# Expert gathers of a two-layer decoder kernel: the small gathers are issued first, the row sums are placed later and closer together, and a background job beside them takes larger steps

## The chip, the cores and the metric

One core of one Trainium2 chip. The metric is the device time of one execution of the whole program in microseconds (us); the median of three runs is compared. Below, PE is TensorE (PEld its weight loads), DVE is VectorE, ACT is ScalarE, POOL is GpSimd, and SP is the engine that issues most DMAs.

## The reference, cut to what matters

The program is a two-layer decoder trunk over 512 tokens of width 1024: three token mixers, cross attention, then a retrieval over 16,384 single-neuron experts (PEER), each with a residual, and a last norm. The change touches the PEER part only:

```
q = (h @ wq).reshape(bsz, length, PEER_HEADS, 2, PEER_DH)
s = jnp.einsum('blhpd,hpkd->blhpk', q, keys)
s_top, i_top = lax.top_k(s, 16)
...                                   # best 16 of the 256 sums per head: idx; gates = softmax(best)
u = u_tab[ii]                         # 128 experts per token (8 heads x 16)
act = gelu(einsum('bthkd,btd->bthk', u, hh)) * gg
vv = v_tab[ii]
y = einsum('bthk,bthkd->btd', act, vv)
```

## The kernel before, in words

`experts_stage` does this part, once per layer. It doesn't gather for most tokens. It multiplies every token with all of `peer_u` (the dots, `dots_of`), takes the gelu, stores it by expert in DRAM (`gelu_of_dots`), builds for tokens 64 to 511 a dense table of gates, and in a second pass multiplies all of `peer_v` with gelu times gate. That second pass, the **sums**, has 128 tiles (n = 0 to 127), each of 128 experts. Every float32 product is made of three matmuls with operands split in a high and a low part. For a tile:

- SP loads `v` (512 KB, `load_v`), as soon as DVE has made the low part of `v` two tiles before; in tiles 0, 4, 8, ... it first loads `act` and `gate` for four tiles (896 KB each, L1767 and L1768). SP issues strictly in this order.
- DVE multiplies `act` by `gate` (L2098, 448 columns), ACT makes the high part of `v` (L1945) when PE has ended tile n-2, and that of `act` (L1947); DVE makes the low parts `vl` (L2100) and `al` (L2102). This is `high_v` and `low_v`.
- PE runs 24 matmuls of 448 columns (`sums_of`, L1882), with all sums kept in PSUM over the 128 tiles.

Tokens 0 to 63 (the **few**) are done by gathers. Their 128 experts are split in two halves, spread over 128 partitions, so there are `HS` = 64 slots. For slot c, POOL gathers 128 dots of 4 bytes into column c of `pick_d` (L1835) and 128 rows of `peer_v`, 4 KB each, into `rows[c % 3]` (L1836). DVE's `join(c)` multiplies the column of dots by the gates of the few (L2060, 128x1) and adds row times weight to `acc` (L2066, 128x1024; L2063 for c = 0). Only three `rows` buffers exist, so POOL gathers slot c when `join(c-3)` is done. Where the joins stand among the 128 tiles is written out by hand, after `low_v(n)`:

```
for c in range(HS):
    joins.setdefault(JOIN0 + c * 7 // 4, []).append(c)
```

In layer 0, DVE and ACT also compute the tables of the next layer's S5 mixer during the sums (`TableWork`). It is a list of steps with hand-set costs, `SMALL` = 1 or `WIDE` = 8 (128x2048 elements); `advance` runs steps until the share of the tile is used up, and what is used too much is owed:

```
elif 24 <= n < 108:
    owed = advance(second, WIDE - 3 * SMALL, owed)
```

`second` has 233 units of cost; the last 64 are four `combine`, each two 128x2048 operations for one WIDE step (L897, L898) and one for the next (L900). The finished tables (7.4 MB) are stored by SP in tiles 104, 109, 114 and 119. The few's dots, gates and the stored dots are all there when POOL starts to gather, right after the last dots have been stored, at tile 1 or so of the sums.

Of the kernel before, what the change touches and what calls it, by code (L numbers as in the profile page):

```python
# [48 lines left out]
ALU = mybir.AluOpType  # L49
# [795 lines left out]
SMALL, WIDE, PACE = 1, 8, 10  # L845


def advance(steps, share, owed=0):

    owed += share  # L850
    while owed > 0:
        cost = next(steps, None)
        if cost is None:
            return 0
        owed -= cost
    return owed
# [798 lines left out]
def experts_stage(nc, m, io, l, h_hi, h_lo, val, idx, sc, few, u, below, picks, gates_dram, dots_dram, psum):  # L1655
# [8 lines left out]
    NBT, NH = N // BT, N // HT  # L1664
    HS = SLOTS // 2
    NG = 3
    JOIN0 = 10
    KEY0, CH0, LIST0, HOT0, V0 = 2, 7, 17, 45, 122
    hkk = [P, PH, TOPK, TOPK]
    wide = [P, G, P, Q]  # L1670
    with ExitStack() as ctx, stage(nc, "u_hi", "u_lo", "dot_mm", "gelu_done", "dots_out0", "dots_out1",
# [63 lines left out]
        pick, pick_w, pick_d, token = picks  # L1735
        every_v = io["peer_v"].rearrange("r p d -> (r p) d")
        every_dot = dots_dram.rearrange("n p (t a) -> (n p t) a", a=1)
        rows_here = lambda c: 32 * (l * len(range(c % NG, HS, NG)) + c // NG + 1)
        joins = {}
        for c in range(HS):  # L1740
            joins.setdefault(JOIN0 + c * 7 // 4, []).append(c)
        fw = lambda t: t[:].rearrange("p k e -> p (k e)")
        dot_bank = lambda n: psum[:, n % 2, :]
        list_bank = lambda tb: psum[:, 6 + tb % 2, :]
        with nc.Block() as block:
# [62 lines left out]
            @block.gpsimd  # L1808
            def _(pool):
                def sums(tb):  # L1810
                    v4 = val[:, tb].rearrange("p (h s) k -> p h s k", s=2)
                    left = v4[:, :, 0, :].rearrange("p h (a b) -> p h a b", b=1).broadcast_to(hkk)
                    right = v4[:, :, 1, :].rearrange("p h (a b) -> p h a b", a=1).broadcast_to(hkk)
                    pool.tensor_tensor(cand[tb % 2][:].rearrange("p h (a b) -> p h a b", b=TOPK), left, right, ALU.add).then_inc(s["sums_ready"], 1)

                pool.wait_ge(s["keys_chosen"], 1)
                sums(0)
                sums(1)
                for tb in range(TB):
                    for i in range(2):  # L1820
                        pool.wait_ge(s["marked"], 2 * tb + i + 1)
                        index = idxf[tb % 2][:, :, i, :].rearrange("p h (c k) -> p h c k", k=1).broadcast_to(hkk)
                        pool.tensor_tensor(hot[tb % 2][i][:], hot[tb % 2][i][:], index, ALU.mult).then_inc(s["numbered"], 1)
                    if tb + 2 < TB:
                        sums(tb + 2)

                pool.wait_ge(s["spread"], 32)
                pool.wait_ge(s["dot_mm"], PK)
                for c in range(2):
                    pool.wait_ge(gate_out[c], 16 * (NH // 2))  # L1830
                    pool.wait_ge(dots_out[c], 16 * (PK // 2))
                for c in range(HS):
                    if c >= NG:
                        pool.wait_ge(s["joined"], c - NG + 1)
                    pool.indirect_dma_start(pick_d[:, c:c + 1], None, every_dot, bass.IndirectOffsetOnAxis(ap=pick[:, 1, c:c + 1], axis=0)).then_inc(m.rows_picked[c % NG], 16)  # L1835
                    pool.indirect_dma_start(rows[c % NG][:], None, every_v, bass.IndirectOffsetOnAxis(ap=pick[:, 0, c:c + 1], axis=0)).then_inc(m.rows_picked[c % NG], 16)  # L1836

            @block.tensor
# [144 lines left out]
            def _(v):  # L1983
# [58 lines left out]
                def pick_few():  # L2042
# [9 lines left out]
                    st.settle()  # L2052
                    v.engine_nop().then_inc(s["picked"], 1)

                def join(c):
                    if c == 0:
                        v.wait_ge(s["spread"], 32)
                    v.wait_ge(m.rows_picked[c % NG], rows_here(c))
                    d = pick_d[:, c:c + 1]
                    v.tensor_tensor(d, d, pick_w[:, c:c + 1], ALU.mult).then_inc(s["weighed_few"], 1)  # L2060
                    v.wait_ge(s["weighed_few"], c + 1)
                    if c == 0:
                        v.tensor_scalar(acc[:], rows[0][:], pick_d[:, 0:1], None, ALU.mult).then_inc(s["joined"], 1)  # L2063
                    else:
                        v.wait_ge(s["joined"], c)
                        v.scalar_tensor_tensor(acc[:], rows[c % NG][:], pick_d[:, c:c + 1], acc[:], ALU.mult, ALU.add).then_inc(s["joined"], 1)  # L2066
# [25 lines left out]
                def low_v(n):  # L2092
                    p, g, r = n % 2, n // GE, n % GE
                    if r == 0:
                        v.wait_ge(g_in[g % 2], 16 * (g // 2 + 1))
                        v.wait_ge(d_in[g % 2], 16 * (g // 2 + 1))
                    x = act[g % 2][:, r, :].rearrange("p (c t) -> p c t", t=HT)
                    v.tensor_tensor(x, x, gate[g % 2][:, :, r, :], ALU.mult).then_inc(s["gated"], 1)  # L2098
                    v.wait_ge(s["v_hi"], n + 1)
                    v.tensor_tensor(vl[p][:], vv[p][:], vh[p][:].bitcast(F32), ALU.subtract).then_inc(s["v_lo"], 1)  # L2100
                    v.wait_ge(s["act_hi"], n + 1)
                    v.tensor_tensor(al[p][:], act[g % 2][:, r, :], ah[p][:].bitcast(F32), ALU.subtract).then_inc(s["act_lo"], 1)  # L2102
# [40 lines left out]
                if work is not None:  # L2143
                    first, second, owed = work.angles(v), work.powers_and_phases(v), 0
                for n in range(2, PK):
                    low_v(n)
                    if work is not None:
                        if 6 <= n < 20:
                            advance(first, WIDE)
                        elif 24 <= n < 108:  # L2150
                            owed = advance(second, WIDE - 3 * SMALL, owed)
                        elif n == 108:
                            advance(second, 1000)
                            work.last(v)
                    for c in joins.get(n, ()):
                        join(c)
                for half in range(2):
# [266 lines left out]
def trunk(nc, io):  # L2424
    m = Resident()
    m.X = nc.alloc_sbuf_tensor("X", [P, TB, D], F32)
    m.ident = nc.alloc_sbuf_tensor("ident", [P, P], F32)
    m.perm = nc.alloc_sbuf_tensor("perm", [P, P], F32)
    m.ones = nc.alloc_sbuf_tensor("ones", [P, P], F32)
    m.one_col = nc.alloc_sbuf_tensor("one_col", [P, 2 * HC - 1], F32)  # L2430
    m.cols = nc.alloc_sbuf_tensor("cols", [P, 3], F32)
    m.sin = nc.alloc_sbuf_tensor("sin", [P, T], F32)
    m.cos = nc.alloc_sbuf_tensor("cos", [P, T], F32)
    m.lb_all = nc.alloc_sbuf_tensor("lb_all", [P, L, H], F32)
    m.small = nc.alloc_sbuf_tensor("small", [P, L, NSMALL], F32)
    psum = nc.alloc_psum_tensor("psum", [P, 8, 512], F32)
    _pool[:] = [nc.alloc_semaphore(f"stage_sem{i}") for i in range(75)]
    m.rows_picked = [nc.alloc_semaphore(f"rows_picked{i}") for i in range(3)]
    m.memory_in = nc.alloc_semaphore("memory_in")
    m.memory_dram = nc.dram_tensor("keys_and_values_of_memory", (L, P, KD * MEM + MB * D), F32, kind="Internal").ap()  # L2440
    m.tables_dram = nc.dram_tensor("tables_at_rest", (L, P, 3 * G5 * N5 + G5 * (2 * J5 + 1) * C5), F32, kind="Internal").ap()
    m.u_in = [nc.alloc_semaphore(f"u_in{r}") for r in range(RING)]
    m.gates_in = [nc.alloc_semaphore(f"gates_in{i}") for i in range(3)]
    m.rest_dram = nc.dram_tensor("gates_at_rest", (6, P, 4 * T), F32, kind="Internal").ap()
    m.weights_in = [[nc.alloc_semaphore(f"weights_in{i}{p}") for p in range(2)] for i in range(2)]
    m.gates_dram = nc.dram_tensor("gates_by_token", (T // 32, P, P * 32), F32, kind="Internal").ap()
    m.dots_dram = nc.dram_tensor("gelu_of_dots", (PK, P, T), F32, kind="Internal").ap()
    memory_layers(nc, m, io, psum)
    for l in range(L):
        sm = m.small[:, l, :]  # L2450
        mixer_layer(nc, m, io, l, sm, psum)
        cross_layer(nc, m, io, l, sm, psum)
        expert_layer(nc, m, io, l, sm, psum)
    final_stage(nc, m, io)
# [80 lines left out]
```

## Time and profile before

| | |
|---|---|
| runs | 5116.41, 5097.4, 5102.61 us; median 5102.61 |
| the profiled execution | 5116.41 us, of which the span of instructions is 5114.7 us |
| PE busy | 4700.7 us (92%), mean granted clock 0.961 |
| DVE / ACT / POOL busy | 2729.9 us (53%) / 1747.2 us (34%) / 478.7 us (9%) |
| sums of layer 0 | 1994 to 2655 us of the span |
| sums of layer 1 | 4454 to 5095 us of the span |

Times in the rows are microseconds from the start of the span. A group "A <- B: x, y, z" of waits says that A waited for B x us in total, y times, at most z us. A clock of 1.00 is 2.4 GHz, one of 0.50 is 1.2 GHz. A matmul's record overlaps that of the next, so PE's duration per matmul (0.36 us) is longer than its pace (0.21 us).

### The profile page before, as it was taken

To read this page: it belongs to the slowest core of one execution; us is meant where nothing else is said; L and a number is where in the kernel's file an instruction comes from. 1 tells how busy PE (TensorE), PEld (TensorE's weight loads), DVE (VectorE), ACT (ScalarE), POOL (GpSimd) and SP (SyncE) were. 2 spreads that over 40 slices of the span, in tenths; PEclk is the share of its full clock that TensorE was granted. 3 is DMA by queue.
4 is the path that set the end of the run, shared out by engine and by line. 5 is a ranking of instruction groups with operands and counts; after the bars stand their busy time and mean duration, and the time that the engine had idled before them with its cause. 6 is when DMAs were issued, how large, how long until landed. Compare 5 with 4: busy or idle time off the path is not lost. (4 is left out here: it accounts for less than half of the span.)

```text
span 5114.7 us, 57498 instructions
## 1 busy us (share of the span) xinstructions
PE 4700.7 (92%) x23144; PEld 3955.0 (77%) x23144; DVE 2729.9 (53%) x4469; ACT 1747.2 (34%) x2141; POOL 478.7 (9%) x332
## 2 busy tenths in 40 slices
PE   5799689889999999999989977887999999999998
PEld 4577667667888888988978765675788888889997
DVE  6422544337975533787652145443698554256665
ACT  3322332323335543333332232322333555223333
POOL 0000210000300000222200011000021000012220
PEclk9899888989999999999999988999999999999999
DMA  4323023212446555777852211320244566578785
GB/s 174 154 83 131 22 78 134 95 58 71 143 142 206 205 197 193 259 248 252 286 192 99 99 70 68 116 107 32 79 146 143 190 206 209 176 238 264 253 265 188
DMA packets 339048, 801.64 MB, mean 157 GB/s; under 512 B 25441, under 2 KB 202465, under 8 KB 319841
## 3 DMA queue, kind: packets, MB, share of 16 engines
q1 hardware_dynamic: 316256, 730.79, 42.3%
q0 software_dynamic: 22528, 67.19, 3.9%
q8 instruction: 184, 3.01, 0.2%
q14 instruction: 80, 0.65, 0.0%
HBM read 633.17 MB, written 159.91 MB: 155 GB/s over the span
## 5 line engine op out<-in xcount | busy, mean ns | idle before, releaser
L1882 PE MATMUL psum<-al,vh 128*128 128x448 f32 x2048 | 757.2, 370 | 22.9 <-DVE al L2102 22.6
L1882 PE MATMUL psum<-ah,vl 128*128 128x448 f32 x2048 | 755.3, 369 | 0.0
L1882 PE MATMUL psum<-ah,vh 128*128 128x448 f32 x2048 | 755.1, 369 | 0.0
L1989 DVE TENSOR_TENSOR ul<-u,uh 128x1024 fp32r<-128x1024 f32 x256 | 364.5, 1425 | 613.1 <-ACT uh L1914 610.9
L306 DVE TENSOR_TENSOR w_lo<-w,w_hi 128x1024 fp32r<-128x1024 f32 x200 | 244.3, 1225 | 743.2 <-ACT w_hi L301 741.8
L1945 ACT CAST vh<-v 128x1024 fp32r<-128x1024 f32 x256 | 269.1, 1051 | 852.7 <-PE psum L1882 642.8
L2100 DVE TENSOR_TENSOR vl<-v,vh 128x1024 fp32r<-128x1024 f32 x256 | 313.8, 1226 | 419.7 <-ACT vh L1945 392.5
L1848 PE MATMUL psum<-h_lo,uh 128*128 128x512 f32 x2048 | 517.4, 395 | 13.8 <-DVE ul L1989 13.8
L1848 PE MATMUL psum<-h_hi,ul 128*128 128x512 f32 x2048 | 507.5, 390 | 0.0
L1848 PE MATMUL psum<-h_hi,uh 128*128 128x512 f32 x2048 | 505.8, 389 | 0.0
L1848 PEld LDWEIGHTS psum<-h_lo,uh 128*128 128x128 f32 x2048 | 380.9, 189 | 93.0 <-DVE ul L1989 16.3
L1848 PEld LDWEIGHTS psum<-h_hi,ul 128*128 128x128 f32 x2048 | 385.4, 188 | 81.5
L1848 PEld LDWEIGHTS psum<-h_hi,uh 128*128 128x128 f32 x2048 | 384.4, 188 | 79.9
L1882 PEld LDWEIGHTS psum<-al,vh 128*128 128x128 f32 x2048 | 386.8, 189 | 66.0 <-DVE vl L2100 26.9
L1882 PEld LDWEIGHTS psum<-ah,vh 128*128 128x128 f32 x2048 | 386.7, 189 | 37.0
L1882 PEld LDWEIGHTS psum<-ah,vl 128*128 128x128 f32 x2048 | 386.9, 189 | 36.8
L1920 ACT ACTIVATE ge<-psum 128x512 f32<-128x512 f32 x256 | 153.2, 598 | 746.1 <-PE psum L1848 745.9
L1835 POOL DMA_INDIRECT pick_d<-gelu_of_dots,pick x128 | 137.6, 1075 | 1939.9 <-DMA gelu_of_dots<-ge 1092.3
L1914 ACT CAST uh<-u 128x1024 fp32r<-128x1024 f32 x256 | 266.2, 1041 | 96.0 <-DMA u<-in_peer_u 94.7
L301 ACT CAST w_hi<-w 128x1024 fp32r<-128x1024 f32 x200 | 209.7, 1052 | 185.2 <-PE psum L289 171.3
L280 PE MATMUL psum<-hT_lo,w_hi 128*128 128x512 f32 x960 | 248.5, 400 | 14.8 <-DVE w_lo L306 10.6
L280 PE MATMUL psum<-hT_hi,w_lo 128*128 128x512 f32 x960 | 241.3, 393 | 0.0
(436 smaller groups left out, 6754.2 us busy)
## 6 DMA issues: line engine op xcount, KB each, us to landing
u<-in_peer_u SPq DMA_DIRECT2D x256, 512.0 KB, 3.8
v<-in_peer_v SPq DMA_DIRECT2D x256, 512.0 KB
gelu_of_dots<-ge SPq DMA_DIRECT2D x256, 256.0 KB, 2.1
gates_by_token<-held SPq DMA_DIRECT2D x28, 2048.0 KB, 7.5
act<-gelu_of_dots SPq DMA_DIRECT2D x64, 896.0 KB
gate<-gates_by_token SPq DMA_DIRECT2D x64, 896.0 KB
w<-in_w_fm SPq DMA_DIRECT2D x12, 2048.0 KB, 7.9
w<-in_w_gate SPq DMA_DIRECT2D x12, 2048.0 KB, 7.9
```

The lines of the kernel that those rows point to most:

```text
L280: mm = matmul(self.ps[:, q, 0:self.N], w[:, k, :], a[:, k, 0:self.N], start=(x == 0 and k == 0), stop=(x == 2 and k == KD - 1))
L301: a.copy(self.shaped(self.hi[q % 2]), self.unit_of(p, q)).then_inc(self.s["hi_done"], 1)
L306: v.tensor_tensor(self.shaped(self.lo[q % 2]), self.unit_of(p, q), self.shaped(self.hi[q % 2]).bitcast(F32), ALU.subtract).then_inc(self.s ...
L1835: pool.indirect_dma_start(pick_d[:, c:c + 1], None, every_dot, bass.IndirectOffsetOnAxis(ap=pick[:, 1, c:c + 1], axis=0)).then_inc(m.rows_ ...
L1848: mm = nc.tensor.matmul(dot_bank(n), w[r][:, k, :], h[:, k, :], start=(x == 0 and k == 0), stop=(x == 2 and k == KD - 1))
L1882: mm = nc.tensor.matmul(psum[:, k, 0:N], w[p][:, k * P:(k + 1) * P], q[p][:], start=(n == 0 and x == 0), stop=(n == PK - 1 and x == 2))
L1914: a.copy(fw(uh[r]), u[r][:]).then_inc(s["u_hi"], 1)
L1920: a.activation(ge[n % 2][:], dot_bank(n), ACT.Gelu_apprx_tanh).then_inc(s["gelu_done"], 1)
L1945: a.copy(vh[p][:], vv[p][:]).then_inc(s["v_hi"], 1)
L1989: v.tensor_tensor(fw(ul[r]), u[r][:], fw(uh[r]).bitcast(F32), ALU.subtract).then_inc(s["u_lo"], 1)
L2100: v.tensor_tensor(vl[p][:], vv[p][:], vh[p][:].bitcast(F32), ALU.subtract).then_inc(s["v_lo"], 1)
```

## The change: what it does

The 64 gathers of dots are issued before all gathers of rows, on a semaphore of their own, with no wait between them. The 64 multiplications of one column become one multiplication of 64 columns (`weigh_few`), once, ahead of the first join. The joins start in tile 36 in place of 10, at one in 11/8 tiles in place of one in 7/4; the last one is in tile 122 in place of 120. The table work of layer 0 gets 6 units per tile in place of 5.

```
-    JOIN0 = 10
+    JOIN0 = 36
...
-        rows_here = lambda c: 32 * (l * len(range(c % NG, HS, NG)) + c // NG + 1)
+        rows_here = lambda c: 16 * (l * len(range(c % NG, HS, NG)) + c // NG + 1)
...
-            joins.setdefault(JOIN0 + c * 7 // 4, []).append(c)
+            joins.setdefault(JOIN0 + c * 11 // 8, []).append(c)
...
                 for c in range(HS):
+                    pool.indirect_dma_start(pick_d[:, c:c + 1], None, every_dot, bass.IndirectOffsetOnAxis(ap=pick[:, 1, c:c + 1], axis=0)).then_inc(m.dots_picked, 16)
+                for c in range(HS):
                     if c >= NG:
                         pool.wait_ge(s["joined"], c - NG + 1)
-                    pool.indirect_dma_start(pick_d[:, c:c + 1], None, every_dot, bass.IndirectOffsetOnAxis(ap=pick[:, 1, c:c + 1], axis=0)).then_inc(m.rows_picked[c % NG], 16)
                     pool.indirect_dma_start(rows[c % NG][:], None, every_v, bass.IndirectOffsetOnAxis(ap=pick[:, 0, c:c + 1], axis=0)).then_inc(m.rows_picked[c % NG], 16)
...
+                def weigh_few():
+                    v.wait_ge(s["spread"], 32)
+                    v.wait_ge(m.dots_picked, 16 * HS * (l + 1))
+                    v.tensor_tensor(pick_d[:], pick_d[:], pick_w[:], ALU.mult).then_inc(s["weighed_few"], 1)
+                    v.wait_ge(s["weighed_few"], 1)
+
                 def join(c):
-                    if c == 0:
-                        v.wait_ge(s["spread"], 32)
                     v.wait_ge(m.rows_picked[c % NG], rows_here(c))
-                    d = pick_d[:, c:c + 1]
-                    v.tensor_tensor(d, d, pick_w[:, c:c + 1], ALU.mult).then_inc(s["weighed_few"], 1)
-                    v.wait_ge(s["weighed_few"], c + 1)
...
-                            owed = advance(second, WIDE - 3 * SMALL, owed)
+                            owed = advance(second, WIDE - 2 * SMALL, owed)
...
+                    if n == JOIN0 - 1:
+                        weigh_few()
                     for c in joins.get(n, ()):
                         join(c)
...
+    m.dots_picked = nc.alloc_semaphore("dots_picked")
```

## Rows read from the trace of the kernel before

**Rows 1.** The page's costliest groups: the first matmul group of the sums.
```profile
L1882 PE MATMUL psum<-al,vh 128*128 128x448 f32 x2048 | 757.2, 370 | 22.9 <-DVE al L2102 22.6
```

**Rows 2.** Busy time by stretch: both sums; columns PE, PEld, DVE, ACT, POOL, clock, DMA, GB/s.
```profile
1994.00:2655.00 661.00, 641.59 (x3087) 582.59 (x3086) 449.54 (x633) 203.42 (x266) 138.54 (x128) 0.99 0.77 252
4454.00:5095.00 641.00, 637.51 (x3090) 579.50 (x3090) 382.72 (x515) 193.65 (x257) 133.32 (x128) 1.00 0.76 246
```

**Rows 3.** Waits, layer 0's sums, 1980 to 2660 us, of the weight loads.
```profile
PEld psum L1882 <- DVE vl L2100: 23.5, 12, 4.6
```

**Rows 4.** Waits of the weight loads, 2265 to 2355 us (tiles 55 to 70 of layer 0).
```profile
PEld psum L1882 <- DVE vl L2100: 8.4, 4, 4.6
```

**Rows 5.** Waits of the weight loads, 2555 to 2625 us (tiles 111 to 123 of layer 0).
```profile
PEld psum L1882 <- DVE vl L2100: 8.8, 3, 4.2
```

**Rows 6.** Waits of the weight loads, 2014 to 2022 us (tile 4 of layer 0).
```profile
PEld psum L1882 <- DVE vl L2100: 1.1, 1, 1.1
```

**Rows 7.** Timelines of ACT (first row) and DVE, 4486 to 4493 us, tiles 7 and 8 of layer 1.
```profile
4488.98 1.05 ACT L1945 CAST vh<-v 128x1024 fp32r<-128x1024 f32 x1 [3.45 <-PE psum L1882]
...
4486.78 0.62 DVE L2098 TENSOR_TENSOR act<-act,gate 128x448 f32<-128x448 f32 x1
...
4491.20 0.62 DVE L2102 TENSOR_TENSOR al<-act,ah 128x448 fp32r<-128x448 f32 x1
4491.74 0.62 DVE L2098 TENSOR_TENSOR act<-act,gate 128x448 f32<-128x448 f32 x1
```

**Rows 8.** Busy time by stretch, columns as Rows 2: behind the two longest stalls of the sums.
```profile
2291.20:2296.40 5.20, 5.20 (x14) 4.63 (x15) 5.13 (x6) 0.56 (x1) 0.54 (x1) 0.50 0.87 279
...
4477.30:4480.90 3.60, 3.60 (x11) 3.21 (x12) 2.51 (x4) 0.57 (x1) 0.00 (x0) 0.53 0.76 184
```

**Rows 9.** Timeline of POOL, 4456 to 4516 us, start of layer 1's gathers.
```profile
4457.93 0.99 POOL L1835 DMA_INDIRECT pick_d<-gelu_of_dots,pick  x1 [546.31 <-DMA gelu_of_dots<-ge]
...
4464.38 0.95 POOL L1836 DMA_INDIRECT rows<-in_peer_v,pick  x1 [0.30 <-issue]
4507.83 1.08 POOL L1835 DMA_INDIRECT pick_d<-gelu_of_dots,pick  x1 [42.50 <-DVE acc L2063]
```

**Rows 10.** DMA queues, 4458 to 4473 us: packets, MB, share of the 16 engines' time.
```profile
q1 hardware_dynamic: 2806, 3.58, 72.0%
q0 software_dynamic: 528, 1.57, 27.9%
```

**Rows 11.** Timelines of DVE and PEld, 4466 to 4486 us, tile 4 of layer 1.
```profile
4472.97 0.63 DVE L2098 TENSOR_TENSOR act<-act,gate 128x448 f32<-128x448 f32 x1 [5.86 <-DMA gate<-gates_by_token]
...
4477.18 0.19 PEld L1882 LDWEIGHTS psum<-al,vh 128*128 128x128 f32 x1 [3.47 <-DVE vl L2100]
```

**Rows 12.** Timeline of DVE, 2331 to 2352 us, tiles 67 to 69 of layer 0.
```profile
2337.71 2.28 DVE L897 TENSOR_TENSOR gb<-bc,zr 128x2048 f32<-128x2048 f32 x1
...
2342.22 0.16 DVE L2060 TENSOR_TENSOR pick_d<-pick_d,pick_w 128x1 f32<-128x1 f32 x1
2342.42 1.28 DVE L2066 SCALAR_TENSOR_TENSOR acc<-rows,pick_d,acc 128x1024 f32<-128x1024 f32 x1
2343.62 0.62 DVE L2098 TENSOR_TENSOR act<-act,gate 128x448 f32<-128x448 f32 x1
...
2345.82 0.62 DVE L2098 TENSOR_TENSOR act<-act,gate 128x448 f32<-128x448 f32 x1
...
2348.03 2.28 DVE L900 TENSOR_TENSOR gb<-gb,half 128x2048 f32<-128x2048 f32 x1
```

**Rows 13.** Timeline of DVE, 2600 to 2612 us, tile 120 of layer 0.
```profile
2605.84 0.63 DVE L2098 TENSOR_TENSOR act<-act,gate 128x448 f32<-128x448 f32 x1 [5.07 <-DMA gate<-gates_by_token]
```

**Rows 14.** Waits of DVE, 4610 to 5060 us (tiles 32 to 122 of layer 1).
```profile
DVE act L2098 <- DMA gate<-gates_by_token: 12.7, 12, 2.0
```

**Rows 15.** DMA queue of POOL, 4635 to 4725 us, columns as Rows 10.
```profile
q0 software_dynamic: 1760, 5.25, 19.0%
```

**Rows 16.** Busy time by stretch, columns as Rows 2: layer 0 while tables are stored.
```profile
2570.00:2585.00 15.00, 15.00 (x75) 13.62 (x74) 6.04 (x8) 3.14 (x5) 3.33 (x4) 1.00 1.04 376
```

## The prediction, on record before the run

> **What bounds the kernel now.** I read the page's groups first, for what the engine that does the sums waits for; then the stretches of the two sums; then the waits of the weight loads, stretch by stretch; then the timelines at the places found. PE is the bound of this stage: its matmuls wait 22.9 us in both layers together, all of it for DVE's `al` [rows 1]. PE is busy in nearly all of both stretches, 641.6 of 661 us and 637.5 of 641 us [rows 2]. So the change can win little: the stalls of PE and what its clock loses behind them. It can lose more, since DVE (450 of 661 us in layer 0) and the DMA engines (0.77 and 0.76) have room, but not without end [rows 2].
>
> The pace of a tile is 4.96 us, from one `act` product to the next [rows 7]. Within it the order is this: ACT starts `vh` at 4488.98, when PE has ended the tile two before and begins the one before; `al` ends at 4491.82 [rows 7]. PE wants it at 4488.98 + 4.96 = 4493.94. So what makes a tile late is hidden up to about 2 us; beyond that PE stalls.
>
> In layer 0 the weight loads wait 23.5 us [rows 3], in three places: 8.4 us at tiles 57 to 68, where table work and joins overfill DVE [rows 4]; 8.8 us at tiles 112, 116 and 120, where table stores crowd the loads of `act` and `gate` [rows 5]; and the start, with 1.1 us at tile 4 [rows 6] and one stall at tile 2. Layer 1 has one that counts: 3.47 us at tile 4, where DVE waited 5.86 us for `gate` [rows 11].
>
> The clock adds to it. Behind the stall at tile 58 PE was granted 0.50 for 5.2 us, and behind that of layer 1's tile 4 0.53 for 3.6 us [rows 8]: 2.6 and 1.7 us of work lost. I call this a dip.
>
> **The change part by part.**
>
> *Dots first, rows later.* The first six gathers run from 4457.93 to 4465.3, and the next only at 4507.8, when join 0 is done [rows 9]. In the 15 us from 4458 the DMA engines are full (72.0 + 27.9%), and 27.9% of them, 4.2 us, is POOL's queue: three row gathers of 1.57 MB in all, 1.4 us each [rows 10]. They lie ahead of the `gate` load for tile 4. After the change only dots go there, some 14 in that time, of 512 bytes each. The `gate` lands 4.2 us earlier, against a stall of 3.3 to 3.5 us [rows 11]: the stall goes, and its dip with it. Layer 1: -3.3 - 1.7 = -5.0 us. Layer 0: its 1.1 us at tile 4 [rows 6] goes to 0.2: -0.9 us. The stall at tile 2 comes before the rows flow and stays. If POOL's traffic took nothing from the loads, the term would be 0; it can't be more than the two stalls and two dips, -8 us.
>
> The Trainium skill (DMA: Bandwidth & Descriptors, Issuing engines are not separate DMA queues) says that DMAs of SP and POOL run on the same 16 engines and interleave; by its full rate of 436 GB/s (Anatomy of one DMA) the 1.57 MB would be an estimated 3.6 us in place of 4.2, and the stall would go all the same. The trace agrees on the sharing: the two shares fill the time together.
>
> The 64 gathers of dots cost POOL 1.08 + 0.30 us each [rows 9], 89 us in a row, 18 tiles. They need to be there at tile 35, and the first rows at 36; both are, by 15 tiles. POOL has nothing else to do. If this cover were gone, DVE would wait in tile 35; it would take gathers of 2.7 us each. The three row gathers then stand together at about tile 20; they replace gathers that stood there singly, and I give them nothing.
>
> *One multiplication.* A join takes 2342.22 to 2343.62 = 1.40 us, without the small product 1.20 [rows 12]. 64 x 0.20 = 13 us of DVE per layer, all under PE except where DVE is overfull, and there it is in the next term. `weigh_few` is one short instruction in place of 64.
>
> *Denser joins and larger steps, on DVE, layer 0.* From [rows 12]: a tile without extras takes DVE 2.20 us (2343.62 to 2345.82), a `combine` pair 4.51 (2337.71 to 2342.22), its third operation 2.3. The list's first 169 units come before the first pair. At 5 per tile that is tile 24 + 33.8, so 57; at 6, tile 24 + 28.2, so 52. Before, in tiles 57 to 67: 11 x 2.20 + 7 joins x 1.40 + 4 x 4.51 + 3 x 2.3 + 1.8 of small products = 60.8 us, against 11 x 4.96 = 54.6: 6.2 over. After, the same lies in tiles 52 to 60, with joins in 52, 53, 55, 56, 58, 59, 60: 9 x 2.20 + 7 x 1.20 + 18.0 + 6.9 + 0.4 = 53.5, against 44.6: 8.9 over. That is 2.7 us more stall (before, 6.2 over showed as 8.4 [rows 4]). If the steps stayed at 5 per tile, the term would be nearly 0. At most it adds the whole 8.9. The dip behind it was 2.6 us; more stalls close together make it 2.6 to 5.2: I take +1.3. Term: +4.0. In tiles 24 to 35 there are no joins, so 6 units fit.
>
> *Denser joins on the DMA engines.* Each join sends off one row gather. Before, 64 joins in 110 tiles, 2.3 per group of four tiles; after, 8 in 11, 2.9. While tables are stored in layer 0 the DMA engines are full (1.04) [rows 16], and a gather costs PE what it takes, 1.4 us. With the last row gather before behind tile 115 and after behind tile 118, the window ahead of tile 116 gets one more and that ahead of tile 120 two more: 3 x 1.4 = +4.2. Tile 120 waited 5.07 us for `gate` already [rows 13]; longer stalls, longer dips: +1.5. Term: +5.7. If the loads won against the gathers it is 0, if all are hit twice it is 11.
>
> In between the engines are not full. Row gathers are 19.0% of 90 us there, 5.25 MB, so 10 gathers of 1.7 us [rows 15]. Before, DVE waited for `gate` 12 times in tiles 32 to 122, at most 2.0 us [rows 14], just what is hidden. 0.6 gathers more per group make the load of `act` and `gate` 1.0 us later, in 21 groups per layer. Ends: 0 if it is all hidden, 21 us per layer if nothing is. Since most groups have their 2 us unused and only some are at the edge, I take 3 us per layer: +6.
>
> *The end.* The last join moves from tile 120 to 122 of 128, and the fold of `acc` waits for loads of tile 127 anyway: 0. If these last five tiles did not cover it, it would cost one join, 1.2 us.
>
> *Sum.* -5.0 - 0.9 + 4.0 + 5.7 + 6.0 = +9.8 us. On the profiled execution's own 5116.4 us this makes 5126. That execution is the slowest of the three, 13.8 us over the median, so against the median 5102.6 I forecast 5112 us.
>
> **The rivals.**
>
> *A, slower: the row gathers starve the dense half.* Place: the `gate` and `act` loads of tiles 40 to 120 in both layers. For it: `gate` waits reach 2.0 us already [rows 14], and after the change three gathers fall in nearly every group of four tiles. Against it: the share of 0.76 [rows 2] leaves a quarter of the time free, and a wait in one group gives the next more lead. Price: with nothing hidden 42 us in place of 6, so 5148. It passes +0.5% when the mean loss per group passes 0.5 us (42 groups x 0.5 = 21, and 3.8 from the other terms). The Trainium skill's rule named above speaks for this rival: more traffic from POOL is taken out of SP's loads.
>
> *B, it is all hidden.* The margin of 2 us swallows the denser gathers, and the start still wins: -5.9 + 4.0 + about 2 = 0, 5103 us. For it: none of layer 1's 12 waits there went past the 2 us that are hidden [rows 14].
>
> *C, faster.* Early relief in both layers, DVE's stretch better through the shorter joins, and the end not worse: -5.9 - 2, so 5095. To pass -0.5%, 25.5 us, nearly all stalls (23.5 + 3.5) and the dips (4.3 in [rows 8], perhaps twice that in all) would have to go, and I see causes for a quarter of them only.
>
> *D, DVE is overfilled more than worked out.* With dips through the whole of tiles 52 to 61, the 4.0 becomes about 15: 5123.
>
> *E, the change doesn't do what it says.* The row gathers could be late for their joins: three buffers give a gather 3 x 11/8 tiles, 20 us, and one took 1.4 to 1.7 us of the DMA engines [rows 10, 15]. DVE would then wait in `join`. Price, if half the joins waited 1 us: 64 us less what is hidden, about 5130. Little speaks for it.
>
> **How the numbers follow.** Forecast (+3 to +18 us): 0.46. B (-5 to +3): 0.27. C: 0.08. D: 0.07. A: 0.10. E: 0.02. A measurement of this kernel can tell about 0.5%, 25.5 us, from no change: the three runs of before alone are 19 us apart. Faster by more than that takes the part of C that I can't account for: 0.03. Slower: A nearly whole, E and a tail of D: 0.13. Within: 0.84. The predicted time is the likeliest case's, 5112. Range: down to a little under C, 5090, up to halfway into A, 5137.
>
> **What would show it.** In the profile after: POOL's first 64 instructions are dots, 85 to 90 us long; in layer 1 no stall at tile 4 and no clock of 0.5 behind it; stalls at tiles 52 to 61 in place of 57 to 68 in layer 0, 10 to 12 us; waits for `gate` at tiles 116 and 120 of layer 0 longer by 1.4 and 2.8 us; DVE's waits for `gate` in layer 1's dense half more in number, PE's loss there 1 to 5 us. Wrong would make it: losses at most groups of four tiles (A), a wait of DVE for `rows` (E), or a start that still stalls because `v`, not `gate`, ends last there.

## The result, and the profile of the changed kernel

The changed kernel took 5226.45 us (median of 4 runs, 5225.32 to 5232.09) against 5101.28 us (5097.4 to 5116.41) before: 125 us more, ratio 1.0242 (95% interval 1.022 to 1.0264). The forecast was 5112, the range 5090 to 5137. The profiled execution took 5233.75 us, its span 5232.0, at a mean granted clock of 0.949 (0.961 before).

The page's groups of the sums' matmuls, answering to [rows 1]; behind the bar: busy time, mean ns of one, idle time ahead of them:

```profile
L1883 PE MATMUL psum<-al,vh 128*128 128x448 f32 x2048 | 761.6, 372 | 99.4 <-issue 42.0
L1883 PE MATMUL psum<-ah,vl 128*128 128x448 f32 x2048 | 758.2, 370 | 17.9 <-issue 17.9
L1883 PE MATMUL psum<-ah,vh 128*128 128x448 f32 x2048 | 757.6, 370 | 16.6 <-issue 16.6
```

The idle time went from 22.9 to 99.4 us, and much of it is now put down to "issue", that is, to nothing the profile can name. Two such waits, of both layers together, stand in the list of waits (us in total, times, longest):

```profile
ACT vh L1946 <- remote: 145.8, 6, 53.1
DVE vl L2102 <- issue: 137.3, 8, 52.3
```

Where it happens is seen in busy time by stretch, columns as in [rows 2]: both sums, then three pieces of the start of layer 0's.

```profile
1994.00:2725.00 731.00, 654.78 (x3110) 592.79 (x3108) 442.02 (x575) 203.61 (x266) 138.82 (x128) 0.94 0.70 227
4516.00:5213.00 697.00, 639.07 (x3100) 585.15 (x3099) 373.23 (x453) 194.84 (x257) 130.97 (x128) 0.95 0.71 226
2000.00:2033.00 33.00, 25.39 (x108) 22.69 (x107) 9.21 (x12) 7.66 (x10) 25.21 (x25) 0.87 0.60 195
2033.00:2083.00 50.00, 6.64 (x15) 3.44 (x13) 1.34 (x2) 1.51 (x2) 37.97 (x40) 0.53 0.13 29
2083.00:2100.00 17.00, 12.26 (x40) 10.25 (x41) 7.66 (x21) 3.27 (x6) 1.65 (x2) 0.61 0.44 148
```

In the 50 us from 2033 the rows have 15 matmuls of PE; at its usual pace it runs 24 in 4.96 us. DVE, ACT and the DMA engines were nearly idle too. One engine worked without a pause: POOL, with 40 gathers. Its timeline, first and last gathers of dots:

```profile
1998.87 1.13 POOL L1833 DMA_INDIRECT pick_d<-gelu_of_dots,pick  x1 [545.49 <-DMA gelu_of_dots<-ge]
2000.30 0.95 POOL L1833 DMA_INDIRECT pick_d<-gelu_of_dots,pick  x1 [0.30 <-issue]
...
2079.41 0.94 POOL L1833 DMA_INDIRECT pick_d<-gelu_of_dots,pick  x1 [0.31 <-issue]
2080.65 0.94 POOL L1837 DMA_INDIRECT rows<-in_peer_v,pick  x1 [0.30 <-issue]
```

The same stretch on PE:

```profile
2023.53 0.37 PE L1883 MATMUL psum<-ah,vh 128*128 128x448 f32 x1
2028.94 0.71 PE L1883 MATMUL psum<-al,vh 128*128 128x448 f32 x1 [5.04 <-DVE vl L2102]
...
2033.18 0.57 PE L1883 MATMUL psum<-ah,vh 128*128 128x448 f32 x1
...
2040.63 0.53 PE L1883 MATMUL psum<-ah,vl 128*128 128x448 f32 x1 [1.57 <-issue]
2043.41 0.53 PE L1883 MATMUL psum<-ah,vh 128*128 128x448 f32 x1 [2.25 <-issue]
...
2059.51 0.53 PE L1883 MATMUL psum<-ah,vh 128*128 128x448 f32 x1 [2.27 <-issue]
2083.57 0.71 PE L1883 MATMUL psum<-al,vh 128*128 128x448 f32 x1 [23.52 <-DVE vl L2102]
```

And on ACT:

```profile
2025.96 1.04 ACT L1946 CAST vh<-v 128x1024 fp32r<-128x1024 f32 x1 [8.63 <-remote]
2080.58 1.04 ACT L1946 CAST vh<-v 128x1024 fp32r<-128x1024 f32 x1 [53.12 <-remote]
2093.36 1.04 ACT L1946 CAST vh<-v 128x1024 fp32r<-128x1024 f32 x1 [11.27 <-remote]
```

How they read together: up to tile 4, whose last matmul started at 2023.53, PE goes at its pace. Tile 5 starts 5 us late, and from its middle on nearly each matmul starts 2.1 to 2.8 us behind the last while nothing is waited for. ACT makes `vh` of tile 6 when PE has signalled the end of tile 4. Its `v` was there at about 2020, the last matmul of tile 4 started at 2023.53, and ACT got going at 2080.58. So the signal reached it some 57 us late, and PE then stood for 23.52 us, waiting for `vl` of tile 6. The slow stretch ends within 13 us of POOL's last gather of dots, and after 2100 the sums run as before. ACT's and DVE's own instructions are as long as ever (1.05 us for `vh` before [rows 7], 1.04 after); only what starts them is late. Layer 1 shows the same from 4546 to 4613, with a hole of 24.1 us on PE, beside a run of gathers from 4521 to 4603.

The trace also records each increment of `y_mm`, the semaphore that PE raises at the end of a tile. Undisturbed, it comes 0.38 us behind the start of the tile's last matmul. For tiles 3, 4 and 5 here it comes 7.2, 57.0 and 33.8 us behind, at 2025.88, 2080.51 and 2093.28, and for tile 6 again 0.38 us. ACT starts 0.1 us after each of the three. So ACT did not react late: the increment itself came late, and that of tile 4 came when all matmuls of tile 5 had started. I call such an increment a **late increment**. In the trace of before it comes at 0.38 us in all tiles from 0 to 126 whose record is there.

The DMA engines were not what the others waited for. From 2040 to 2080 us POOL issued 33 gathers, and the only queue with any packets was its own:

```profile
q0 software_dynamic: 1029, 0.02, 1.9%
```

Loads of instructions stand in the DMA records too. There is none between 2033 and 2113 us, and PE goes on at 2083.57 without one, so the hole did not end with instructions that came late.

For all kernels I use one number, worked out from the starts of the sums' matmuls: each interval over 0.45 us between two of them, less the 0.2 us pace, added up: the **gap time**.

| gap time, us | layer 0, tiles 0 to 29 | layer 0, from tile 30 | layer 1, tiles 0 to 29 | layer 1, from tile 30 |
|---|---|---|---|---|
| before | 4.4 | 18.1 | 3.6 | 0.4 |
| changed | 62.3 | 23.2 | 58.0 | 7.0 |

The sum grew by 124 us, about the whole loss, 112 of it at the two starts, beside the runs of gathers. The other 12 us stand where I had forecast losses. (The two profiled executions are 117.3 us apart. PE takes 4.96 us for some tiles and 4.86 for others, in every kernel here: of the 97 tiles from 30 on in layer 1, 79 took 4.96 us before and 78 took 4.86 or 4.87 after. By this alone single executions of one kernel differ by several us.)

Those terms, as waits of the weight loads. Stretches: 2310 to 2390 us (tiles 51 to 66 of layer 0, to [rows 4]); 2615 to 2680 (tiles 112 to 120, to [rows 5]); 4692 to 5185 (the dense half of layer 1). The last row is DVE's wait in that third stretch, to [rows 14].

```profile
PEld psum L1883 <- DVE vl L2102: 11.5, 6, 3.6
...
PEld psum L1883 <- DVE vl L2102: 9.8, 3, 5.5
...
PEld psum L1883 <- DVE vl L2102: 8.3, 7, 1.8
...
DVE act L2100 <- DMA gate<-gates_by_token: 23.3, 16, 4.1
```

At layer 1's tile 4, DVE waited 1.25 us for `gate` in place of 5.86 [rows 11], and PE not at all:

```profile
4531.14 0.62 DVE L2100 TENSOR_TENSOR act<-act,gate 128x448 f32<-128x448 f32 x1 [1.25 <-DMA gate<-gates_by_token]
```

### The profile page after: what moved, and what is told of

It reads as the page before. It is cut to its first block and busy times, and to the rows that moved or that the text cites. A ratio compares the mean times of both kernels' runs of the same rounds, so it can differ in the third digit from the quotient of the medians.

```text
span 5232.0 us, 57350 instructions
## 1 busy us (share of the span) xinstructions
PE 4707.1 (90%) x23144; PEld 3965.7 (76%) x23144; DVE 2709.6 (52%) x4343; ACT 1748.7 (33%) x2141; POOL 476.7 (9%) x332
## 5 line engine op out<-in xcount | busy, mean ns | idle before, releaser
L1883 PE MATMUL psum<-al,vh 128*128 128x448 f32 x2048 | 761.6, 372 | 99.4 <-issue 42.0
L280 PE MATMUL psum<-hT_hi,w_hi 128*128 128x512 f32 x960 | 240.4, 392 | 0.0
```

The lines of the kernel that those rows point to most:

```text
L280: mm = matmul(self.ps[:, q, 0:self.N], w[:, k, :], a[:, k, 0:self.N], start=(x == 0 and k == 0), stop=(x == 2 and k == KD - 1))
L1883: mm = nc.tensor.matmul(psum[:, k, 0:N], w[p][:, k * P:(k + 1) * P], q[p][:], start=(n == 0 and x == 0), stop=(n == PK - 1 and x == 2))
```

## The experiments

"Before" is the time of the kernel before on the same chip. Kernels e1, e2, e11 and e12 were timed in rounds; the others have one execution each, which is enough to tell 125 us from 10, but not 10 from 20: the ten runs of e2 alone lie 30 us apart. Small effects are therefore read from the gap time. Each edit is to the changed kernel unless it says otherwise.

**e1: the schedule without the run.** The kernel before, with the new places of the joins and the larger steps, and the gathers still in pairs.

```
-    JOIN0 = 10
+    JOIN0 = 36
-            joins.setdefault(JOIN0 + c * 7 // 4, []).append(c)
+            joins.setdefault(JOIN0 + c * 11 // 8, []).append(c)
-                            owed = advance(second, WIDE - 3 * SMALL, owed)
+                            owed = advance(second, WIDE - 2 * SMALL, owed)
```

> The kernel before with only the schedule of the change: joins from tile 36 at 11/8 tiles, 6 units of table work per tile; each gather of dots stays beside its gather of rows. Theory (the 64 gathers in a row are what costs): 5100 to 5120 us, no matmul that takes over 1 us, both sums without the hole at tiles 4 to 7. Rival (the denser joins and larger steps cost): 5190 us or more.

Measured: 5129.65 us (5115.8 to 5137.97), before 5099.33; ratio 1.0068 (1.0051 to 1.0085). No hole anywhere. The stall of layer 1's tile 4 stays, since pairs still run ahead of it; the weight loads' wait, 4450 to 4490 us:

```profile
PEld psum L1882 <- DVE vl L2100: 3.6, 1, 3.6
```

So the dense schedule on its own costs 30 us and not 125. That is 10 us more than I had expected at most, and the trace does not show all of it: the execution that was profiled is the fastest of the four, 14 us under their median, and its gap time is 14 us above that of before.

**e2: the change without the unbroken run.** Two gathers of dots per tile of PE.

```
                 for c in range(HS):
+                    if c >= 2 and c % 2 == 0:
+                        pool.wait_ge(s["y_mm"], c // 2)
                     pool.indirect_dma_start(pick_d[:, c:c + 1], ...
```

> The changed kernel, with one edit: POOL waits for PE's tiles, so that two gathers of dots go out per tile in place of one each 1.25 us. Same number of gathers, same semaphore, same place ahead of the rows. Theory (what costs is that they come without a pause): 5095 to 5120 us. Rival (64 gathers of dots ahead of the rows cost, however spaced, or the late joins do): 5190 us or more.

Measured: 5104.7 us (5096.29 to 5126.63, 10 runs), before 5099.33; ratio 1.0012 (0.9998 to 1.0026). No slow matmul is left. Both sums, columns as in [rows 2]:

```profile
1997.00:2657.00 660.00, 631.00 (x3062) 576.21 (x3063) 449.49 (x588) 206.20 (x272) 152.50 (x124) 0.99 0.76 250
4450.00:5088.00 638.00, 622.90 (x3056) 571.44 (x3054) 374.45 (x456) 197.41 (x263) 145.71 (x124) 0.99 0.76 244
```

One wait of POOL takes back some 120 of the 125 us: the cause is the run. What is left, +5.4 us (-1 to +13), answers to the whole of what I had forecast, +9.8. Against e1 it is 25 us faster, so the dots ahead of the rows and the one multiplication together do help the dense schedule; which of the two does is not shown.

**e3 to e9: what about the run does it?** e3 spreads the dots over three semaphores:

```
-  ....then_inc(m.dots_picked, 16)
+  ....then_inc(m.dots_picked[c % 3], 16)
```

> The changed kernel, with the 64 gathers of dots spread over three semaphores, still in a row. Theory of the run without a pause: 5215 to 5240 us, the hole stays at tiles 4 to 7 of both sums. Rival (all 64 on one semaphore, 16 steps each, hold up PE's own signals): 5100 to 5130 us.

Measured: 5231.28 us. The hole stays; it is not the one semaphore.

e4 lets POOL issue 16 in a row and then wait for PE:

```
+                    if c and c % 16 == 0:
+                        pool.wait_ge(s["y_mm"], c // 2)
```

> The changed kernel, with the gathers of dots in four runs of 16 (20 us each), started at tiles 1, 8, 16 and 24. If something piles up in a long run, and PE's slow matmuls began 35 us after the first gather, runs of 20 us are too short for it: 5095 to 5120 us, no slow matmuls. If each gather in a row costs PE its share from the first on: 125 us as before the edit, spread over four places, 5215 to 5240 us.

Measured: 5144.11 us, between my two ranges, so neither theory holds as it was put. Some runs of 16 cost nothing; others delayed PE's signal, with holes of 5.9 us at tile 12 and 2.9 at 21 of layer 0, and 2.8 at 21 and 10.1 at 28 of layer 1. ACT's wait over both layers:

```profile
ACT vh L1948 <- remote: 45.1, 5, 15.5
```

e5 is e2 with three per tile:

```
+                    if c and c % 3 == 0:
+                        pool.wait_ge(s["y_mm"], c // 3)
```

> The changed kernel, with three gathers of dots per tile (POOL waits for PE's tiles); the full run is four per tile, two per tile cost nothing. If the cost comes from having no pause at all: about 5105 us and no matmul above 1 us. If it comes from the rate (something drains at fewer than three gathers per tile): slow matmuls again, 5130 to 5230 us.

Measured: 5107.59 us, before 5102.98 (one run each). No slow matmul: three per 4.96 us do no harm, and four (the unbroken run) cost 125 us.

e6 moves the columns 64 bytes apart, e7 takes the indirection away:

```
e6: -pick_d[:, c:c + 1]     +pick_d[:, c, 0:1]      with pick_d 128x64x16
e7: -pool.indirect_dma_start(pick_d[:, c:c + 1], None, every_dot, ...)
    +pool.dma_start(pick_d[:, c:c + 1], tile_at(dots_dram, c)[:, 0:1], ...)
```

> The changed kernel, all 64 gathers in a row, but the column of each stands 64 bytes from the next in SBUF in place of 4. If neighbouring 4-byte writes of successive gathers into the same few bytes hold the memory up: 5100 to 5130 us. If it is the gathers as such: 5215 to 5240 us, as without the edit.

> The changed kernel, with the 64 gathers by index replaced by 64 plain DMAs of POOL, each one fixed column of 128 x 4 bytes, in a row (the sums of the few tokens then use other dots). If any run of small DMAs made by POOL does it: the hole stays, about 5200 us or more. If it needs the gather by index: 5100 to 5130 us.

e7 leaves out the choice by index: the few get the dots of other experts, and the result is wrong. Only its time says something.

Measured: e6 5247.32 us, the hole stays, so it is not writes to neighbouring bytes. e7 5107.47 us, no hole, though POOL issues its 64 transfers of as many elements even faster, one in 0.53 us, and its run of 34 us is longer than the 20 to 25 us after which the hold begins in the changed kernel. POOL's group in e7:

```profile
L1833 POOL DMA_DIRECT2D pick_d<-gelu_of_dots x128 | 68.3, 636 | 1091.0 <-DMA gelu_of_dots<-ge 1091.0
```

So POOL's issue of DMAs as such, and 128 elements of 4 bytes, are harmless; it takes indirect ones.

e8 first gathers 24 rows of 512 bytes in one run, then paces the dots:

```
+                for c in range(24):
+                    pool.indirect_dma_start(rows[c // 8][:, c % 8 * 128:c % 8 * 128 + 128], ...)
+                pool.wait_ge(m.dots_picked, 16 * (88 * l + 24))
...
+                    if c % 2 == 0:
+                        pool.wait_ge(s["y_mm"], 8 + c * 13 // 32)
```

> The changed kernel, with 24 more gathers by index ahead, in a row, of 128 rows of 512 bytes each (their data is not used); the 64 gathers of dots then go at most two per two tiles and a half's share, from tile 8 on, so that they cost nothing. If a run of gathers costs whatever it moves: slow matmuls during or at the end of the 24, as behind the runs of 16 dots, 8 us or more per layer. If it takes elements of 4 bytes: none, and about 5105 to 5125 us.

Measured: 5113.95 us. A hole of 5.8 us at tile 6 of layer 0, 1.0 and 1.6 us in layer 1; ACT's wait:

```profile
ACT vh L1951 <- remote: 18.0, 4, 9.1
```

The time alone lies in the range of the rival, and layer 1 lost less than the 8 us of the theory. But the late increments are there: in layer 0 those of tiles 3, 4 and 5 came 3.1, 8.2 and 5.1 us behind the start of the last matmul, with the 24 gathers issued at the usual 1.25 us. The hold is there with 128 times the bytes, and no larger than in e4. It does not come from elements being tiny.

e9 allows three gathers in flight (`c` waits until `c - 3` has landed):

```
+                    if c >= 3:
+                        pool.wait_ge(m.dots_picked[c % 3], 16 * (l * len(range(c % 3, HS, 3)) + c // 3))
```

> The changed kernel, gathers of dots in a row on three semaphores in turn, but gather c waits until gather c-3 has landed, so never more than three are under way. If the hold comes from gathers that pile up in the DMA queue: it goes, 5100 to 5130 us. If it comes from POOL making one each 1.25 us, which three under way still allow: it stays, 5190 us or more.

Measured: 5105.81 us, before 5098.83; no late increment. POOL's wait for gathers to land:

```profile
POOL pick_d L1835 <- DMA pick_d<-gelu_of_dots,pick: 62.8, 48, 3.1
```

But this wait also stretched the interval to 1.83 us, so e9 did not tell number in flight from rate. The length of a row of POOL, 0.94 us, says nothing of the landing either: by this wait a gather was still under way up to 3.1 us after POOL was ready to issue the third behind it. The Trainium skill (Perfetto Trace Analysis, DMA Instruction — SWDGE (GPSIMD)) says that the end in such a row is when the last descriptor has been generated and not when the data has moved; this wait agrees.

**e10: near the limit.** Seven per two tiles.

```
+                    if c and c % 7 == 0:
+                        pool.wait_ge(s["y_mm"], c // 7 * 2)
```

> The changed kernel, gathers of dots in runs of seven (8.8 us) per two tiles (9.9 us), between three per tile, which cost nothing, and the full run. If any short pause lets PE go on: 5100 to 5120 us. If there is a rate between three and four per tile from which PE falls behind, and 3.5 is above it: matmuls held up again, 5130 us or more.

Measured: 5122.9 us, before 5098.83; holes of 4.5 us at tile 12 of layer 0 and of 2.5, 1.5 and 1.4 us at tiles 5, 8 and 19 of layer 1. The time lies between my two ranges, and one execution does not tell it well from e5 (5107.59). The gap time does, 12.6 us at the starts against 2.8 in e5, and increments came up to 6.4 us late. So 3.5 per tile in bursts of seven already costs some 10 us.

**e13 to e15: number in flight, rate, or the lack of anything in between.** e13 is e9 with eight in place of three:

> The changed kernel, but gather c of the dots waits until gather c-8 has landed (eight semaphores in turn; at most eight in flight, where e9 allowed three and had no hold at a mean interval of 1.8 us). A wait of eight gathers should seldom bind, so the mean interval should stay near 1.25 to 1.35 us. Theory R (the rate at which the gathers are issued holds up PE, whether or not they pile up): the hole stays, some 5210 to 5235 us, sums of about 715 and 685 us. Theory F (it takes more than some few gathers that have not landed yet; the rate alone does nothing): no hole, 5100 to 5115 us. In between, at a mean interval of 1.5 us or more, it tells nothing new against e10.

Measured: 5219.56 us, before 5095.82: the hole is back, 24.1 us in layer 0 and 23.4 in layer 1. The whole wait of POOL ahead of its dots, apart from the first of each layer:

```profile
POOL pick_d L1835 <- issue: 38.4, 126, 0.3
```

The limit of eight never bound, not even in the hole. So the gathers themselves land in time, at most eight under way, while PE's matmuls crawl. It isn't a pile-up of gathers in the DMA queue.

e14 puts a memset between two gathers, and nothing is waited for but the memset before:

```
+                    if c:
+                        if c > 1:
+                            pool.wait_ge(s["filled"], c - 1)
+                        pool.memset(fill[:], 0.0).then_inc(s["filled"], 1)
                     pool.indirect_dma_start(pick_d[:, c:c + 1], ...
```

> The changed kernel with nothing that bounds the gathers in flight and no wait for PE: between two gathers of dots POOL sets a buffer of 128x320 to zero, so that the interval grows from 1.25 to about 1.7 us (a memset of 128x3584 takes 3.1 us, so this one some 0.35 us, with its own issue and semaphore). Theory R (rate): no hold, since e5 had none at three per tile, 1.65 us: 5100 to 5115 us. Its rival, that only a wait for PE or for landed gathers clears what piles up (e2, e5, e9 all had one or the other): the hold stays in some part, 5130 us or more.

Measured: 5112.14 us, before 5095.82; no slow matmul in either layer, gap time at the starts 4.8 and 0.0 us. POOL's timeline:

```profile
1999.52 0.96 POOL L1837 DMA_INDIRECT pick_d<-gelu_of_dots,pick  x1 [0.16 <-issue]
2000.47 0.39 POOL L1836 MEMSET fill<- 128x320 f32 x1
2001.02 0.95 POOL L1837 DMA_INDIRECT pick_d<-gelu_of_dots,pick  x1 [0.17 <-issue]
```

One gather in 1.50 us (1.63 on average, as some rows are longer) is harmless, with no bound on anything. e15 makes the memset 128x64:

> e14 with a memset of 128x64 in place of 128x320. In e14 a gather took 0.95 us, its memset 0.38 us and 0.16 us passed ahead of the next gather, 1.50 us in all, and the hold was gone. The shorter memset should take some 0.16 us (0.22 less), so the interval becomes about 1.28 us, nearly that of the unbroken run (1.25 us), while another instruction of POOL still stands between two gathers. Theory R (the interval alone counts): the hold is back nearly whole, 5200 to 5230 us. Rival (any other instruction between two gathers lets the rest through): no hold, 5100 to 5115 us.

Measured: 5233.77 us, before 5098.33: the whole loss is back, with the other instruction still in between. Its timeline:

```profile
2034.34 0.17 POOL L1836 MEMSET fill<- 128x64 f32 x1
2034.67 0.95 POOL L1837 DMA_INDIRECT pick_d<-gelu_of_dots,pick  x1 [0.16 <-issue]
2035.62 0.17 POOL L1836 MEMSET fill<- 128x64 f32 x1
2035.95 0.95 POOL L1837 DMA_INDIRECT pick_d<-gelu_of_dots,pick  x1 [0.16 <-issue]
```

1.28 us from gather to gather against 1.50: 0.22 us more work of POOL per gather saves 121 us of the kernel. What counts is the rate, and how long it is kept up (e4, e8, e10).

All kernels whose 64 indirect gathers of dots are issued ahead of the rows, apart from e8 with its other 24, in order of rate. The interval is POOL's busy and idle time for its gathers of dots (and memsets), without the first wait of a layer, over their number:

| kernel | mean interval, us | gap time at both starts, us |
|---|---|---|
| changed / e6 / e13 / e3 | 1.28 / 1.28 / 1.29 / 1.30 | 120 / 127 / 113 / 114 |
| e15, short memset | 1.38, 1.28 where undisturbed | 122 |
| e10, seven per two tiles | 1.50 | 12.6 |
| e5, three per tile | 1.58 | 2.8 |
| e11 / e12, three per tile | 1.61 / 1.62 | 2.5 / 2.6 |
| e14, long memset | 1.63, 1.50 where undisturbed | 4.8 |
| e9, three in flight | 1.83 | 4.9 |
| e4, 16 in a row, then a pause | 2.29, about 1.3 inside a run | 26.2 |
| e2, two per tile | 2.39 | 2.7 |

**e11 and e12: something better than both?** e11 has three dots per tile, and joins from tile 26 at one in 3/2 tiles, small steps of the table work, and the stores at tiles 88, 96, 104 and 112. e12 has three per tile and only the stores moved.

```
-    JOIN0 = 36
+    JOIN0 = 26
-            joins.setdefault(JOIN0 + c * 11 // 8, []).append(c)
+            joins.setdefault(JOIN0 + c * 3 // 2, []).append(c)
-                            owed = advance(second, WIDE - 2 * SMALL, owed)
+                            owed = advance(second, WIDE - 4 * SMALL, owed)
...
-                    if work is not None and n in (104, 109, 114, 119):
-                        work.store(sp, (n - 104) // 5)
+                    if work is not None and n in (88, 96, 104, 112):
+                        work.store(sp, (n - 88) // 8)
```

> The changed kernel, with three gathers of dots per tile, joins from tile 26 at two per three tiles, 4 units of table work per tile, and the tables stored in tiles 88, 96, 104 and 112, right behind the loads of act and gate. Theory (without the run, what is left is the sum of the small terms): layer 1's start keeps its 5 us, the DVE stalls of layer 0 (8.4 us before) go to about 2, and those of the table stores (8.8 us) to under 3: 17 to 22 us under before, 5078 to 5086 us. Rival (the row gathers take the same from the loads wherever they stand, and the gain is within what can be measured): 5095 to 5105 us.

> The changed kernel with three gathers of dots per tile and with the table stores moved as in the best schedule, but with the joins and the table work of the change. The stalls at tiles 116 and 120 of layer 0 (4.8 and 3.9 us with three per tile) should go to under 1 us each, and the DVE stalls at tiles 52 to 64 stay: 5090 to 5102 us. If the crowding comes from the row gathers and not from where the stores stand, 5102 to 5110 us.

Measured: e11 5102.57 us (5093.64 to 5112.37, 12 runs), before 5098.83 (23 runs); ratio 1.0007 (0.9996 to 1.0017). e12 5107.98 us (5100.15 to 5121.11, 10 runs), ratio 1.0017 (1.0007 to 1.0027). Both times lie in the range of the rival, and the gain I expected of e11 did not come. Waits of the weight loads behind the first store, e11 from 2445 to 2600 us of its span, then e12 from 2480 to 2600:

```profile
PEld psum L1885 <- DVE vl L2104: 16.2, 8, 2.9
```

```profile
PEld psum L1885 <- DVE vl L2104: 11.2, 5, 3.2
```

In e12 the three long stalls now stand at tiles 97, 105 and 113, each one tile behind where the last stores went, and those at tiles 116 and 120 are gone: the stores crowd the loads wherever they are put. Whether sparser row gathers would shorten the three stalls, as my rival for e12 has it, is not tested. No version beat the kernel before.

## Why the prediction was wrong, step by step

**The step that failed** is in "Dots first, rows later": "The 64 gathers of dots cost POOL 1.08 + 0.30 us each, 89 us in a row, 18 tiles. ... POOL has nothing else to do." I priced the run by who waits for its data, found a cover of 15 tiles, and set the cost to nothing. That part came true: 64 gathers in 82 us (1998.87 to 2080.65), and nobody waited for a dot. But the run took PE, ACT and DVE with it: 112 us of gap time, and e2 gives some 120 of the 125 us back by breaking it. None of the rivals A to E had this place. A bound from both sides was called for here, since the trace of before shows no run of more than six gathers [rows 9], and then 42.5 us without any; I treated "POOL is free" as "its work is free".

**The other terms**, measured where the run doesn't disturb them. "The thirteen" are the profiled executions of the changed kernel and of e2 to e10 and e13 to e15, which all have the joins, the table work and the stores of the change:

- The start: forecast -5.9 us. In e2 the stall at layer 1's tile 4 is gone (no wait of the weight loads from 4445 to 4490 us), and the gap time at the starts is 2.7 in place of 8.0 us: -5.3, where the stalls alone (without the dip) were forecast at -4.2. The reason is borne out by e1, where the pairs run ahead of tile 4 and the stall is 3.6 us.
- DVE's overfull stretch: forecast at tiles 52 to 60, 2.7 us more stall and a dip. In the changed kernel 11.5 us at tiles 52 to 64, against 8.4: +3.1; in e2 13.6: +5.2. Over the thirteen the gap time of tiles 50 to 69 is 9.9 us on average, 8.3 before. The place is right, and the size is near.
- The table stores: forecast +4.2 and a dip of 1.5. Measured 9.8 against 8.8, +1.0, and in e2 6.6, -2.2. Tile 116 waited longer (5.5 against 2.5 us), tile 120 shorter (3.5 against 4.2). Over the thirteen the gap time from tile 111 on is 6.5 to 10.0 us, 8.5 on average, and it was 8.5 before. The term should have been near 0: the crowding there follows the stores, as e12 shows, and a gather more hardly changes it.
- The dense half: forecast 3 us per layer. Layer 1's weight loads waited 8.3 us (e2: 9.3) where they waited for none of DVE's work before. As gap time over the thirteen, layer 1 lost 6.1 us from tile 30 on, 0.4 before, and layer 0 lost 3.4 us outside the stretches above (tiles 30 to 49 and 70 to 110), 1.3 before. So layer 1's share was twice the forecast, layer 0's two thirds of it, and both together +7.8 against +6. DVE's waits for `gate` went from 12.7 to 23.3 us and from at most 2.0 to 4.1, and PE paid 7 times.
- Together: forecast +9.8, e2 +5.4 (-1 to +13). Most of the difference is the term of the table stores, +5.7 with its dip, that did not come.

**The rivals.** A, the row gathers starve the dense half: it is real, but at some 8 us in layer 1 and not 21 per layer. B: the denser gathers were not all hidden. C: the gain at the start came, and no other. D: DVE's term was 3 to 5 us, not 15. E: nobody waited for `rows`. The time came out on A's side, far beyond A's price of 5148, for a reason that wasn't A's. The chance of 0.13 for "slower" rested on mechanisms that were worth a few us.

**What stays open.** What carries the rate of indirect gathers over to PE is not shown. The runs exclude one shared semaphore (e3), neighbouring writes (e6), POOL's DMAs as such (e7), tiny elements (e8), gathers that pile up unlanded (e13) and the lack of another instruction in between (e15), and the DMA records of layer 0 exclude instructions loaded late. A backlog of something that takes about 1.5 us per indirect gather would fit: at 1.28 us it grows, it shows after some 16 gathers (the increment of tile 3, 20 us in), in e4 only in some of the runs of 16, in e10 at 1.50 us a little, at 1.58 not at all, and it outlasts the run by 13 us. That is an argument from the table and not a measurement. It isn't shown either whether PE's matmuls ended late or only their end was reported late; slow starts of matmuls and late increments stand side by side in the trace. And e1's 30 us are explained in part only.

## What to carry to other kernels

An engine with nothing to do is not free to use: price what a burst on it does to the others, above all when the trace of before shows no burst of that length, and keep such an unknown in the range. Here 64 indirect gathers issued on POOL 1.28 us apart held up an engine that neither waits for them nor shares data with them; runs of 16 did so in part, and bursts of seven (3.5 per tile) a little. Spread over time, by a wait on the bound engine's progress (three per tile) or by 0.4 us of other work between two (1.50 us apart), they showed no such cost. And when many engines go idle together with their waits put down to "issue" or "remote", look for the one that is busy all through.

## What the runs showed of the hardware that I had not expected

- 64 indirect gathers of 128 elements at one per 1.28 us stretched PE's interval between matmuls from 0.21 us to 2.1 to 2.8 us, delayed PE's semaphore increment for a tile from 0.38 to 57.0 us behind the start of its last matmul, and cost some 60 us per run. At one per 1.50 us in an even row there was none of it (e14).
- PE's pace for the same 24 matmuls of a tile is 4.86 us in some tiles and 4.96 us in others, in every kernel here; why is not shown.
- A plain DMA of POOL for 128 elements of 4 bytes takes 0.53 us of POOL (64 in 34 us), an indirect one 0.95 us and 0.30 us until the next.
- A memset of 128x64 takes 0.17 us on POOL, one of 128x320 0.38 us, with 0.16 us ahead of the next gather.
